# First two chunks of projection 6 placed among the last rounds of the banded attention branch

### What does this kernel compute?

```python
def chunk_band_attention(q, k, v, rel_bias):      # 8 heads of 64, chunks of 64 tokens, block-causal
    z = jnp.einsum('bhnqd,bhnkd->bhnqk', qc, kb) * scale + bias[None, :, None]
    z = jnp.where(valid[None, None, :, None, :], z, NEG_INF)
    prob = jax.nn.softmax(z, axis=-1)
    return jnp.einsum('bhnqk,bhnkd->bhnqd', prob, vb).reshape(b, h, s, d)

# second_block, in the middle
qkv = u @ w_in
a = merge_heads(stick_breaking_attention(q_a, k_a, v_a))   # "stick-breaking heads", 512 columns
b = merge_heads(chunk_band_attention(q_b, k_b, v_b, rel_bias))   # "banded heads", 512 columns
mixed = concat([rms_norm(a, g_out_sb), rms_norm(b, g_out_ch)])
h = h + rms_norm(mixed @ w_out, g_mix_post)        # mixed @ w_out is "projection 6"
```

### What was edited?

- The first four tiles of chunks 0 and 1 of projection 6 leave the head of `project_out` and are issued in steps 17 and 18 of the banded branch, each ahead of the transposes of its step (rounds 14 and 15).
- The conversion of the weights of chunk 0 moves from step 16 to 14 on ScalarE and from 17 to 15 on VectorE; that of chunk 1 from step 19 to 16 on ScalarE and 17 on VectorE. Chunk 1's weights go to another buffer, chunk 2's to the one that chunk 1's had.
- `heads_stats` of the banded heads comes after chunk 3 in place of chunk 1, so still behind two chunks of the head of `project_out`.
- Two conversions for the next stage move to one step of projection 6's second half.

```diff
--- before.py
+++ after.py
@@ -135,7 +135,7 @@
         SP0L = [at(f"SP0L{n}", OFF_T + n * 2 * KB, [P, SEQ], F32R) for n in (2, 3, 8, 9)]
         AHS, ALS = at("AHS", OFF_X, [P, 4, SEQ], F32R), at("ALS", OFF_X + 8 * KB, [P, 4, SEQ], F32R)
 
-        KEPT_AT = {"p2": (16, 24, 64, 72, 80, 32, 40, 88), "p6": ("w0", "w1", 64, 72, 0, 32, 40, 8),
+        KEPT_AT = {"p2": (16, 24, 64, 72, 80, 32, 40, 88), "p6": ("w0", 64, "w1", 72, 0, 32, 40, 8),
                    "pg": (88, 64, 16, 24, 48, 56, 72, 80)}
         KEPT = {kb: (hb(f"KEPT_H{kb}", kb, [P, 1024], F32R), hb(f"KEPT_L{kb}", kb + 4, [P, 1024], F32R))
                 for kb in (0, 8, 16, 24, 32, 40, 48, 56, 64, 72, 80, 88)}
@@ -860,8 +860,9 @@
                     if phase == "p6" and m == 0:
                         hi_of_weights(up)
                         hi_of_weights(up + 1)
-                    elif phase == "p6" and m < 3:
-                        hi_of_weights(up + m + 1)
+                    elif phase == "p6" and m == 2:
+                        hi_of_weights(up + 2)
+                        hi_of_weights(up + 3)
                     y_out(t + 1, m, B[uses[phase, 8 + m][0]], Y_H)
                     for k in ((), (), (0,), (1, 2), (3, 4), (5,), (6,), (7,))[m]:
                         next_hi(t, k, scale)
@@ -1021,10 +1022,12 @@
                     p = (m - 8) // 4
                     for s in range(2):
                         head_out(BDN, 2 * p + s, YB, BAND["pv"], 8 * p + 7 + s)
+                if m == 14:
+                    hi_of_weights(D_P6)
                 if m == 16:
-                    hi_of_weights(D_P6)
+                    wait(act, BAND["s"], 32)
+                    hi_of_weights(D_P6 + 1)
                 if m == 19:
-                    hi_of_weights(D_P6 + 1)
                     hi_of_weights(D_P6 + 2)
 
             softmax_pairs(BAND_UNITS, BAND, band_ahead)
@@ -1537,10 +1540,11 @@
                     heads_scaled(SBN, (m - 8) // 2, YA, V2_SB, T[11], T[2:4])
                 if m in (9, 11, 13, 15):
                     heads_lo(SBN, (m - 9) // 2, T[2:4], MAH, MAL)
+                if m == 15:
+                    lo_of_weights(D_P6)
                 if m == 17:
-                    lo_of_weights(D_P6)
+                    lo_of_weights(D_P6 + 1)
                 if m == 19:
-                    lo_of_weights(D_P6 + 1)
                     lo_of_weights(D_P6 + 2)
 
             softmax_pairs(BAND_UNITS, BAND, band_ahead)
@@ -1793,6 +1797,8 @@
                         score_pair([S[:, 0:L] for S in outs], [x["q"] for x in pair], [x["k"] for x in pair], False)
                         for S, x in zip(outs, pair):
                             tag["s"].mark(mat(S[:, L - P:L], IDB[:, :], x["mask"], start=False, stop=True))
+                    if tag is BAND and m in (17, 18):
+                        p6_ahead(m - 17)
                     if tag is BAND and m < 3:
                         dense_steps(first_step(32 + m), first_step(33 + m))
                     if 3 <= m < N + 3:
@@ -1868,8 +1874,10 @@
             def project_out(phase, d0, t, uh, ul, bank_free, then, ready):
 
                 for m in range(6):
-                    if m == 2:
+                    if m == (4 if phase == "p6" else 2):
                         then()
+                    if phase == "p6" and m < 2:
+                        continue
                     bank_free(m)
                     half_chunk(d0 + m, bank_of(phase, m), uh, ul, t, None, tiles=range(4))
                 for m in range(6):
@@ -2052,12 +2060,16 @@
                     wait(pe, BAND["lo"], 2 * m - 6)
                     heads_stats(SBN, B[7])
 
+            def p6_ahead(m):
+                wait(pe, SBN["lo"], 4)
+                wait(pe, BAND["max"], 32)
+                half_chunk(D_P6 + m, bank_of("p6", m), lambda k: MAH[:, k, :], lambda k: MAL[:, k, :], 4, None, tiles=range(4))
+
             def band_first(m, s):
                 if m % 4 == 0:
                     wait(pe, BDN["y"], 2 * (m // 4 - 1) + s + 1) if m else wait(pe, SBN["y"], 7 + s)
 
             softmax_pairs(BAND_UNITS, BAND, band_ahead, band_first)
-            wait(pe, SBN["lo"], 4)
             project_out("p6", D_P6, 4, lambda k: (MAH if k < 4 else MBH)[:, k % 4, :], lambda k: (MAL if k < 4 else MBL)[:, k % 4, :],
                         bank_free=lambda m: wait(pe, *((BAND["max"], 30), (BAND["max"], 30), (BDN["y"], 7), (BDN["y"], 8), (BAND["lo"], 32), (BAND["max"], 32))[m]),
                         then=lambda: heads_stats(BDN, B[6]),
```

### What does the profiler show before the change?

The page is one execution under the profiler, slowest core; times in us unless marked ns, Lnnn a source line. Parts: engine busy times, 40 slices in busy tenths (PEclk is TensorE's granted clock), DMA queues, the critical chain, the costliest instruction groups (busy, mean ns, idle before and its releaser), DMA issues.

```text
span 1536.9 us, 21948 instructions
## 1 busy us (share of the span) xinstructions
PE 1458.6 (95%) x8504; PEld 1230.2 (80%) x8504; DVE 835.5 (54%) x1444; ACT 685.5 (45%) x1303; POOL 204.7 (13%) x319
## 2 busy tenths in 40 slices
PE   4899999899999999999999999989999999999997
PEld 2788876578988888888888787769888888888986
DVE  5777736776554444432275576574754444422464
ACT  4554535676542232321353566676442222321553
POOL 0000000443410000000130223451300000000211
PEclk9999999999999999999999999999999999999998
DMA  9623440003023333333404221402033323332321
GB/s 372 230 96 96 122 166 10 1 2 137 29 69 96 97 97 101 97 98 98 137 15 151 70 69 42 153 28 96 15 110 96 96 96 96 97 109 89 117 83 55
DMA packets 41970, 147.23 MB, mean 96 GB/s; under 512 B 4624, under 2 KB 6688, under 8 KB 41504
## 3 DMA queue, kind: packets, MB, share of 16 engines
q1 hardware_dynamic: 38240, 129.55, 26.1%
q0 software_dynamic: 3072, 15.71, 2.8%
q10 hardware_dynamic: 576, 0.85, 0.2%
HBM read 141.91 MB, written 4.19 MB: 95 GB/s over the span
## 4 chain that ended last, share of the span: by engine, by line
PE 81%; DVE 8%; ACT 6%; issue 3%; DMA 1%; POOL 1%; SPq 0%; DVEq 0%; ACTq 0%; POOLq 0%
PE B L279 25%; PE B L280 24%; PE B L281 24%; PE B L1732 2%; ACT T L608 2%; PE B L1968 1%; PE B L1811 1%; DVE WADA L1134 1%; DVE AL L1336 1%; PE B L1711 1%; DMA X<-in_x 1%; ACT AH L608 1%; PE B L1590 1%; DVE X L1099 1%; DVE KEPT_L L1086 1%
## 5 line engine op out<-in xcount | busy, mean ns | idle before, releaser
L279 PE MATMUL B<-UH,WH 128*128 128x512 f32 (+1 forms) x1120 | 422.5, 377 | 15.1 <-DVE UL L1106 5.9
L280 PE MATMUL B<-UL,WH 128*128 128x512 f32 (+1 forms) x1120 | 418.1, 373 | 0.0
L281 PE MATMUL B<-UH,WL 128*128 128x512 f32 (+1 forms) x1120 | 417.6, 373 | 0.0
L279 PEld LDWEIGHTS B<-UH,WH 128*128 128x128 f32 x1120 | 213.3, 190 | 56.0 <-DVE UL L1106 8.0
L608 ACT ACTIVATE WH<-RAW 128x1024 fp32r<-128x1024 f32 x178 | 186.6, 1052 | 126.5 <-DMA RAW<-in_stream 108.2
L281 PEld LDWEIGHTS B<-UH,WL 128*128 128x128 f32 x1120 | 213.2, 190 | 36.7
L280 PEld LDWEIGHTS B<-UL,WH 128*128 128x128 f32 x1120 | 213.4, 191 | 35.8
L1088 DVE TENSOR_TENSOR WL<-RAW,WH 128x1024 fp32r<-128x1024 f32 x98 | 121.0, 1239 | 156.0 <-ACT WH L608 155.7
L608 ACT ACTIVATE T<-B 128x256 f32<-128x256 f32 (+3 forms) x207 | 96.7, 467 | 130.2 <-PE B L281 72.6
L1413 DVE TENSOR_TENSOR WL<-RAW,WH 128x1024 fp32r<-128x1024 f32 x80 | 98.0, 1225 | 76.7 <-ACT WH L608 74.0
L502 POOL TENSOR_TENSOR T<-T,T 128x256 f32<-128x256 f32 x60 | 54.6, 910 | 552.3 <-ACT T L608 551.8
(11 more groups left out here) (338 smaller groups left out, 2866.3 us busy)
## 6 DMA issues: line engine op xcount, KB each, us to landing
RAW<-in_stream SPq DMA_DIRECT2D x202, 512.0 KB, 3.6
WADA<-in_w_ada SPq DMA_DIRECT2D x4, 2048.0 KB, 19.0
RAW<-in_stream SPq DMA_DIRECT2D x16, 384.0 KB, 3.5
WADA<-in_w_ada SPq DMA_DIRECT2D x4, 1024.0 KB, 18.4
W<-in_w POOLq DMA_DIRECT2D x2, 2048.0 KB, 11.1
X<-in_x SPq DMA_DIRECT2D x2, 1024.0 KB, 10.3
DECAY<-in_decay POOLq DMA_DIRECT2D x1, 2048.0 KB, 8.3
X<-in_x POOLq DMA_DIRECT2D x2, 1024.0 KB, 7.8
```

The lines of the kernel that those rows point to most:

```text
L279: nc.tensor.matmul(out, lh, rh, start=start, stop=False, **kw)
L280: nc.tensor.matmul(out, lh, rl, start=False, stop=False, **kw)
L281: return nc.tensor.matmul(out, ll, rh, start=False, stop=stop, **kw)
```

### What were the times without the change?

| what | value |
| --- | --- |
| median of 3 runs | 1538.95 us (1536.96 to 1540.66) |
| profiled execution | 1538.65 us, span 1536.9 us |
| granted TensorE clock, mean | 0.985 |
| busy: PE, weight load, DVE, ACT, POOL | 95%, 80%, 54%, 45%, 13% |
| chain that ended last: PE, DVE, ACT, issue | 81%, 8%, 6%, 3% |

### What was expected?

TensorE doesn't bound the kernel there: a relay of ScalarE, VectorE and GpSimd does, then the banded heads' arrival. 2.3 us later, less 0.5 and 0.2, gave +1.6 us; with 0.8 for the clock, 1541.3 us, range 1537.3 to 1545.0.

### What happened to the run time?

About level: a run takes 0.27% more time than it did.

| | before | after |
| --- | --- | --- |
| median of 15 runs each | 1539.13 us (1536.61 to 1542.23) | 1542.33 us (1540.70 to 1546.86) |
| ratio to before | | 1.0027, 95% interval 1.0018 to 1.0036 |
| profiled execution | 1538.65 us, span 1536.9 us | 1541.37 us, span 1539.6 us |
| granted clock, mean | 0.985 | 0.986 |
| PE busy | 1458.6 us | 1459.8 us |

By the ratio the kernel is slower by 0.27%, about 4.2 us (2.8 to 5.5); the medians lie 3.2 us apart. The two differ because the 15 times after lie in two groups: 8 from 1540.70 to 1542.33 us, mean 1541.5 us, and 7 from 1544.56 to 1546.86 us, mean 1545.6 us, while none of 41 times of the kernel before (these 15 and the 26 timed beside the experiments) is above 1542.61 us. The lower group is 2.5 us above the mean of the 15 times before (1539.0 us), and the two traced executions of the kernel after (1541.37 and 1541.54 us) lie in it.

The account below looks back on a forecast made before the run.

Parts of the forecast that it names:

- 1.6 us for the path: Chain to the banded heads: 2.3 us later at round 14's transposes, about 0.5 and 0.2 us given back, sum +1.6 us.
- 0.8 us for the clock: Added for the clock: a second fall or a costlier chunk 1, against chunk 0 perhaps holding the clock up; 0.8 us.
- moving 2.9 us of matmuls out of the head of the projection: Head of projection 6: 2.9 us of TensorE work there only filled time until the banded heads, so worth almost nothing.
- the early conversions put the transposes of round 14 back by 2.3 us: Rounds 14 and 15: chunk 0's conversion ahead of their softmax, 1.04 us ScalarE then 1.21 us VectorE; chain 2.3 us later.
- 2.1 us had been forecast: End of the last round: 2.3 us later at round 14's transposes, about 0.2 us given back in the last rounds.
- 0.5 us is given back on the way from the last round to the banded heads: Step 19: one conversion less, so the banded heads' arrival gets back about 0.5 us.
- cost double: Chunk 1 among the last rounds: if the first fall of the clock stays, its matmuls take twice as long.
- The forecast second fall: Emptied head of projection 6: some 3 us more idle ahead of the banded heads may drop the clock, costing 2 to 3 us.
- The strongest way to the other side: Last rounds: earlier chunks keep the clock up, conversions hide in idle time, banded heads 3 us earlier, 1535.8 us; faster 0.06.

### Why was the prediction right in direction and range, and where its sum was wrong?

**The outcome and its main cause.** The kernel went from 1539.13 to 1542.33 us (ratio 1.0027, interval 1.0018 to 1.0036). Projection 6 is the output projection, cut into chunks of 128 output features, and it needs the normed heads of the banded attention branch. "Banded heads complete" below is the end of the last write of their low part, which is what the projection's second half waits for. The main cause is the place of their statistics (the sums of squares for the norm): behind chunks 2 and 3 of projection 6, which wait for a bank (0.80 us) and for the low part of a weight chunk (1.26 us). The banded heads were complete 2.81 us later than before. With the statistics put back right behind the last round, and all else as changed, the kernel took 1541.03 us (ratio 1.0012), and the banded heads were complete 2.60 us earlier (here and below, places in two traces are compared after lining them up at a tile ahead of the change). With the statistics alone moved behind chunk 3, and nothing else, it took 1546.21 us (ratio 1.0038), and they were complete 2.57 us later than before.

This accounts for the traces and for the lower of two groups of times: 8 of the 15 times have a mean of 1541.5 us, 2.5 us above the 1539.0 us before. The other 7 lie some 4 us higher, which makes somewhat under half of the mean loss, and no run shows what raises them; their mean granted clock is 0.983 against 0.986. Such times also came in 6 of 9 executions with the statistics alone moved and in 3 of 12 with only the weight conversions early, and in none of 41 of the kernel before.

**Forecast.** 1541.3 us in a range of 1537.3 to 1545.0 us, most likely within 0.2%, with 0.37 on slower. The range held the time and the sign was right. The likeliest class was not: the measured 0.27% is beyond 0.2%, though its interval reaches down to 0.18%. That the number came so near is partly luck. The sum had 1.6 us for the path and 0.8 us for the clock, 2.4 us in all. In the first trace after, without a second fall of the clock, the first copy behind the MLP is 2.42 us late, but from other terms, as follows: one was too large and another had the wrong sign.

**That moving 2.9 us of matmuls out of the head of the projection is worth almost nothing: right.** With the conversions early and no chunk that waits ahead of the statistics, the kernel whose two chunks run among the last rounds had the banded heads complete at 1051.57 us, and the one whose chunks stayed in the head at 1051.93 us: at most 0.36 us for 2.92 us of work. Of it 0.13 us are there at the end of the last round, and for the rest the two kernels differ in the place of the statistics too. Their ratios, 1.0012 and 1.0010, can't be told apart. The work had filled time in which TensorE would have waited for the banded heads anyway.

**That the early conversions put the transposes of round 14 back by 2.3 us: too large.** It was 1.45 us, with or without the moved chunks. The whole 1.04 us of ScalarE and 1.21 us of VectorE were added up, though ScalarE's part showed on VectorE as 0.69 us only (the last low part of the stick-breaking heads, MAL, starts at 1025.60 us, before at 1024.91 us), and MAL itself then took 0.69 instead of 1.07 us. 0.69 - 0.38 + 1.14 for the conversion from start to start gives the 1.45 us by which the row maximum of round 15 was late. Of it 1.12 us were left at the end of the last round, where 2.1 us had been forecast.

**That 0.5 us is given back on the way from the last round to the banded heads: this is the step that failed.** The prediction took the statistics to be where they were, two chunks behind the last round. But the two chunks are others now. Chunks 0 and 1 had had their banks and weights ready: the statistics started 2.98 us behind the end of the last round. Chunks 2 and 3 did not:

```profile
1041.23 0.35 PE L279 MATMUL B<-MAH,KEPT_W 128*128 128x256 f32 x1 [0.80 <-ACT YB L608]
...
1044.15 0.36 PE L279 MATMUL B<-MAH,KEPT_H 128*128 128x256 f32 x1 [1.26 <-DVE KEPT_L L1089]
```

The times in these rows are as in the trace, 0.41 us more than lined up. TensorE first waits for ScalarE to empty the bank of the last round, and then for VectorE's low part of chunk 3, whose high part ScalarE makes only behind both YB copies and the square. The statistics, whose inputs are ready at about 1041.8 us, start at 1045.66 us, 5.45 us behind the last round. Nothing starts on TensorE between 1042.61 and 1044.15 us: work that is ready stays behind work that isn't. The Trainium skill's page "PSUM — Partial Sum Buffer", section "Engine vs sequencer instructions", has matmuls start in program order, and the trace agrees. The chain in order of time (start, length, what) shows that the path to the banded heads goes through it:

```profile
1042.78 1.23 DVE KEPT_L L1089
1044.02 0.14 issue
1044.15 0.36 PE B L279
```

The way from the last round to the complete banded heads took 12.68 us before and 14.37 us after: 1.69 us more instead of 0.5 us less. The sum from the traces is 1.12 + 1.69 = 2.81 us at the banded heads, where 1.6 us was forecast. The place costs as much without these waits: with the statistics alone moved, four chunks stand ahead of them, TensorE waits there for 0.19 us only, and they start 6.27 us behind the last round. How much of the loss is the two waits by themselves no run separates.

**The clock: right as a risk, in some executions.** The clock fell among the last rounds in both kernels, but the low stretch was about 3.4 us long instead of 6.8 us. With the conversions early and the chunks in the head it was again 6.9 us, so it is the chunks among the last rounds that shorten it. Chunk 1 did not cost double: it ran at a granted clock of 1.00, in 1.48 us. The shorter stretch is part of the 0.36 us above and no more. The forecast second fall, around the arrival of the banded heads, was absent in one trace of the changed kernel and present in the other (clock 0.63 in the 4 us where it began), and it cost 1.8 to 1.9 us there, where 2 to 3 us had been forecast. It was also there with the statistics alone moved (0.58) and with the statistics put back right behind the last round (0.64). In these three traces the first copy behind the MLP is later, against the kernel before, by 0.9 to 1.4 us more than the banded heads are; in the two others with an edit that figure lies between -0.4 and 0.1 us. So part of what is left when the statistics are put back (ratio 1.0012) can be this fall. How often it comes is not measured, and it does not make the upper group of times: all three traces with it are of executions below 1542 us. The strongest way to the other side, banded heads 3 us earlier, did not come about: they were never earlier than before.

### What carries over to other kernels?

"Behind two chunks" is not a place in time. When short work that a long chain hangs on stands in a queue behind filler, look up for each piece of filler what it waits for (its bank, its weights, the engine that makes them), and put the short work ahead of the first filler that isn't ready. And before moving filler out of a gap, ask what ends the gap: here it ended with the banded heads, so the 2.9 us that were moved bought at most 0.36 us.

### What did the runs show of the hardware that was not expected?

One and the same kernel, the changed one, had the second fall of the clock in one execution and not in the other, after the same work. The rows below are the same stretch of the program in its two traces, which are 1.99 us apart there; first the trace without the fall, then the one with it:

```profile
1048.00:1052.00 4.00, 3.00 (x24) 2.62 (x22) 3.06 (x5) 2.23 (x5) 0.00 (x0) 1.00 0.54 200
1052.00:1056.00 4.00, 2.61 (x17) 2.20 (x18) 2.45 (x4) 3.21 (x4) 0.00 (x0) 1.00 0.02 4
...
1046.01:1050.01 4.00, 3.15 (x25) 2.76 (x23) 2.91 (x5) 2.24 (x5) 0.00 (x0) 1.00 0.57 207
1050.01:1054.01 4.00, 2.47 (x12) 2.05 (x13) 2.59 (x4) 3.21 (x4) 0.00 (x0) 0.88 0.01 4
```

TensorE was busy for 5.61 of 8 us in both, and none of its waits in this stretch of the trace with the fall was longer than 0.76 us. The fall cost 1.8 to 1.9 us.

Granted clocks of 0.63 and 0.94, as in the 4 us stretches around the fall, are averages over the two levels, 1.2 and 2.4 GHz. In the low stretch three matmuls of 256 columns come every 0.64 us (1053.40, 1054.04, 1054.68 us), which is 768 columns at 1.2 GHz; at the upper level they come every 0.36 us (1055.09, 1055.45, 1055.81 us in the other trace), somewhat more than the 0.32 us of 768 columns at 2.4 GHz. The Trainium skill's page "TensorE: Matmul & The Clock Gate", section "What's actually happening", has these two as the clock's states, and the trace agrees.
